# Strassen products for the second product of both feed-forward blocks

## The edit

The second product of each block takes four feature tiles at a time (4 groups in the first block with 6 tiles left over, 7 in the second with 4 left over), as two pairs. Tokens are cut in two halves of 256, the features of a pair in the even and the odd tile, and the columns in two halves of 512. The 2 x 2 product is formed in Winograd's variant of Strassen's scheme: seven products of 256 tokens, 512 columns, in place of eight.

For it VectorE forms four combinations of 256 columns from the two feature tiles (`f_sum`, in the place of the gain row, which is now loaded late), and all seven pieces are split into high and low. GpSimd forms four sums of raw weights in place. The four raw pieces of a group are loaded into the raw slots and one more in the first block, and into `acc` in the second. The seven parts (128 x 1024 each) are split as chunks of their own; a chunk takes the slot that is freed first. A product's bank is drained with a sign into one quarter of the output, and is then added to by a later product (bank u by four, l by two, c by one). The parts' low halves are all VectorE's; of the up chunks of the second block all but the first four go to GpSimd. An entry of PRODUCTS names the weights' part, the piece of the features, the bank, the quarter of the output and the sign; `sums` runs behind the split of b22 for t1, t3 and t2, and behind that of b21 for t4. The order is two feature tiles, seven products, two feature tiles; what is left over is done in the old way at the end.

```diff
-FFN1_GROUPS = groups_of(D_FF // P, [6, 6, 4, 6])
-FFN2_GROUPS = groups_of(D_FF2 // P, [6, 6, 5, 5, 5, 5])
+SEVEN = {1: 4, 2: 7}
+LAST = {1: D_FF // P - 4 * SEVEN[1], 2: D_FF2 // P - 4 * SEVEN[2]}
...
+PRODUCTS = [("b11", 0, "u", (0, 0), 1), ("t1", 3, "l", (1, 1), 1), ("t2", 5, "u", (0, 1), -1),
+            ("b22", 6, "l", (0, 1), 1), ("t3", 4, "u", (1, 1), -1), ("b21", 1, "c", (0, 0), 1),
+            ("t4", 2, "u", (1, 0), 1)]
+PARTS = {"b11": (0, 0), "b22": (1, 1), "b21": (1, 0), "t1": (0, 0), "t3": (0, 1), "t2": (1, 1), "t4": (1, 0)}
...
+    def by_seven(self, layer, g):
+        held = {part: self.next_chunk(f"down {layer}") for part in PARTS}
+        bank_of = {}
+        for q, (part, _, bank, (row, n), _) in enumerate(PRODUCTS):
+            for p in range(2):
+                t = self.t
+                self.t += 1
+                self.part_tile(t, ("part_out", layer, g, q, p), held[part], bank_of.get((bank, p)))
+                bank_of[bank, p] = t
+                to = layer, 2 * row + p, n
+                self.part_out(layer, q, p, t, self.written.get(to))
+                self.written[to] = t
+                if p == 1:
+                    self.freed[held[part]] = t
+                    self.bring(1)
+        self.turn_banks()
...
+        up(0, 4)
+        for g in range(1, SEVEN[layer]):
+            up(4 * g, 4 * g + 2)
+            self.by_seven(layer, g - 1)
+            up(4 * g + 2, 4 * g + 4)
+        t0, nt = 4 * SEVEN[layer], LAST[layer]
+        up(t0, t0 + 3)
+        self.by_seven(layer, SEVEN[layer] - 1)
+        self.late_gain(layer)
+        up(t0 + 3, t0 + nt)
+        self.last_up = self.t
+        self.exp_ln_tables()
+        rows = self.by_row(f"down {layer}", down_out, nt, src=("f", layer), tile_by_tile=True,
+                           late=(2, 3) if layer == 1 else (), begun=2 if layer == 1 else 4, once=True)
...
-ON_POOL = [n % 5 == 4 for n in range(len(CHUNKS))]
+ON_POOL = [c[1] not in PARTS and (n % 5 == 4 or c[0] == "up 2" and n not in GUESTS) for n, c in enumerate(CHUNKS)]
...
 class TensorProgram(Order):
...
+    def part_tile(self, t, key, n, behind):
+        k = self.k
+        _, layer, g, q, p = key
+        part = PRODUCTS[q][1]
+        hi, lo = (a.rearrange("p (k c) -> p k c", k=2) for a in k.halves_of(n))
+        if behind is None:
+            o = self.take_linear(t)
+        else:
+            self.wait_ge("lin_dve", k.dve_count[behind])
+            b = k.core_bank["tile", t] = k.core_bank["tile", behind]
+            self.ends[b] = [("lin_dve", k.dve_count[t])]
+            o = k.banks[b]
+        rows = slice(P * p, P * p + P)
+        for j in range(2):
+            pair = 2 * g + j
+            self.wait_ge("f_lo_made", f_count(layer, 2 * pair + 1))
+            self.chunk_ready(n)
+            in_hi, in_lo = (a[:, pair % 3, part, rows] for a in (k.f_hi, k.f_lo))
+            self.nc.tensor.matmul(o[:, :], in_hi, hi[:, j, :], start=(behind is None and j == 0), stop=False,
+                                  skip_group_check=True)
+            self.nc.tensor.matmul(o[:, :], in_lo, hi[:, j, :], start=False, stop=False, skip_group_check=True)
+            done = self.nc.tensor.matmul(o[:, :], in_hi, lo[:, j, :], start=False, stop=(j == 1),
+                                         skip_group_check=True)
+        done.then_inc(k.sem["lin_done"], 1)
...
 class ScalarProgram(Order):
...
+    def split_chunk(self, n, size, free):
+        if CHUNKS[n][1] in SUMS:
+            self.wait_ge("w_sum", sum_count(n))
+        else:
+            self.loaded(n)
+        if free is not None:
+            self.wait_ge("lin_done", free + 1)
+        if CHUNKS[n][1] in PARTS:
+            for j, raw in enumerate(k.raw_parts(n)):
+                done = self.act(k.halves_of(n)[0][:, HALVES[j]], raw, ACT.Copy)
+            done.then_inc(k.sem["w_hi"], 1)
+            return
...
 class VectorProgram(Order):
...
+    def f_low(self, layer, f):
...
+        if f % 2 == 0:
+            self.tt(of[1], even[0], even[1], ALU.subtract).then_inc(k.sem["f_comb"], 1)
+            self.wait_ge("f_hi_made", made)
+            self.tt(lo[:, 0, :], even[0], hi[:, 0, :].bitcast(F32), ALU.subtract).then_inc(low, 1)
+        else:
+            self.tt(of[0], even[1], odd[1], ALU.subtract).then_inc(k.sem["f_comb"], 1)
+            self.wait_ge("f_comb", done + 2)
+            self.tt(of[2], of[0], even[0], ALU.subtract).then_inc(k.sem["f_comb"], 1)
+            self.wait_ge("f_comb", done + 3)
+            self.tt(of[3], odd[0], of[2], ALU.add).then_inc(k.sem["f_comb"], 1)
+            self.wait_ge("f_hi_made", made - 1)
+            self.tt(lo[:, 1:3, :].rearrange("p a c -> p (a c)"), t, hi[:, 1:3, :].rearrange("p a c -> p (a c)").bitcast(F32),
+                    ALU.subtract).then_inc(low, 1)
+            self.wait_ge("f_hi_made", made)
+            self.tt(lo[:, 3:7, :].rearrange("p a c -> p (a c)"), k.f_sum[:, :],
+                    hi[:, 3:7, :].rearrange("p a c -> p (a c)").bitcast(F32), ALU.subtract).then_inc(low, 1)
...
+    def part_out(self, layer, q, p, t, before):
+        k = self.k
+        _, _, _, (row, n), sign = PRODUCTS[q]
+        a = (k.acc if layer == 1 else k.x1)[:, 2 * row + p, HALVES[n]]
+        o = self.bank("tile", t)[:, :]
+        self.wait_ge("lin_done", t + 1)
+        if before is None and layer == 1:
+            self.nc.vector.tensor_scalar(a, o, float(sign), None, ALU.mult).then_inc(k.sem["lin_dve"], 1)
+        else:
+            if before is not None:
+                self.wait_ge("lin_dve", k.dve_count[before])
+            self.tt(a, a, o, ALU.add if sign > 0 else ALU.subtract).then_inc(k.sem["lin_dve"], 1)
...
 class PoolProgram(Order):
...
+    def sums(self, n):
...
+        for kind in kinds:
...
+            for j in range(2):
+                out, a, b = {"t1": (x[j][:, low], x[j][:, low], x[j][:, high]),
+                             "t3": (x[j][:, high], x[j][:, high], y[j][:, high]),
+                             "t2": (y[j][:, high], x[j][:, low], y[j][:, high]),
+                             "t4": (y[j][:, low], y[j][:, high], y[j][:, low])}[kind]
+                self.nc.gpsimd.tensor_tensor(out, a, b, ALU.add).then_inc(made, 1)
```

More of the change, by code:

```diff
@@ L118, in catalogue @@
         by_column("up 1", "w_ffn_up", cols(P * f, P))
-    for t0, nt in FFN1_GROUPS:
-        for n in range(2):
-            by_row("down 1", "w_ffn_down", cols(512 * n, 512), P * t0, nt)
+    for g in range(SEVEN[1]):
+        by_seven("down 1", "w_ffn_down", 4 * g)
+    for n in range(2):
+        by_row("down 1", "w_ffn_down", cols(512 * n, 512), P * 4 * SEVEN[1], LAST[1])
     o = OFF2
@@ L131, in catalogue @@
     by_column("up 2", "w_ff1_2", cols(0, D_FF2))
-    for t0, nt in FFN2_GROUPS:
-        for n in range(2):
-            by_row("down 2", "w_ff2_2", cols(512 * n, 512), P * t0, nt)
+    for g in range(SEVEN[2]):
+        by_seven("down 2", "w_ff2_2", 4 * g)
+    for n in range(2):
+        by_row("down 2", "w_ff2_2", cols(512 * n, 512), P * 4 * SEVEN[2], LAST[2])
     return out
 CHUNKS = []
+RAWS = []
 def plan():
-    return CHUNKS
+    return RAWS
 _vec = [("norm_mix_pre", 8), ("norm_ffn_pre", 8), ("g_attn_2", 8), ("g_ffn_2", 8), ("gla_b_alpha", 4),
@@ L331, in og_of, with f_tile, raw, raw_parts @@
         return self.w_hi[:, OG_SLOTS[j // 2], at], self.w_lo[:, OG_SLOTS[j // 2], at]
+    def f_tile(self, layer, m):
+        slot, c = (2 * SEVEN[layer] + m // 3) % 3, S * (m % 3)
+        return tuple(a[:, slot, :, :].rearrange("p a c -> p (a c)")[:, c:c + S] for a in (self.f_hi, self.f_lo))
+    def raw(self, m):
+        slot = RAW_SLOT[m]
+        return self.w_raw[:, slot, :] if slot < NRAW else self.raw_more[:, :] if slot == NRAW else self.acc[:, slot - NRAW - 1, :]
+    def raw_parts(self, n):
+        odd, half = PARTS[CHUNKS[n][1]]
+        return [self.raw(RAW_OF[n][2 * odd + j])[:, HALVES[half]] for j in range(2)]
     def halves_of(self, n):
@@ L407, in residual_count, with in_pair, f_count, f_pair @@
     return 2 * i + n + 1 if stage == 1 else 2 * TT + 4 * i + 2 * n + 2
+def in_pair(layer, f):
+    return f < 4 * SEVEN[layer]
+def f_count(layer, f):
+    count = 0
+    for one in (1, 2):
+        for m in range(4 * SEVEN[one] + LAST[one]):
+            count += 2 if in_pair(one, m) and m % 2 else 1
+            if (one, m) == (layer, f):
+                return count
+def f_pair(layer, f):
+    return (layer - 1) * 2 * SEVEN[1] + f // 2
+def sum_count(n):
+    done = sum(c[1] in SUMS for c in CHUNKS[:n - list(PARTS).index(CHUNKS[n][1])])
+    return 2 * (done + SUMS.index(CHUNKS[n][1]) + 1)
 def finish(*steps):
@@ L771, in merge_phase, with up1, up2, ffn @@
         self.h_from = ("mixed",)
[L773 to L783, removed]
+    def up1(self, first, end):
+        for j in range(max(2 * first, AHEAD), 2 * end):
+            finish(self.by_column("up 1", self.up_out if j % 2 else self.gate_out, 1, f0=j // 2))
+    def up2(self, first, end):
```

(148 more changed lines are left out.)

162 lines of the change are left out of this document (87 added, 75 removed).

## The program it belongs to

```python
D_MODEL, SEQ, D_FF, D_FF_2 = 1024, 512, 2816, 4096

# first layer: x is 512 x 1024
proj = h @ w_in                       # then the gated-linear and the sparse attention, mixed
x = x + rms_norm(mixed @ w_out, norm_mix_post)
h = rms_norm(x, norm_ffn_pre)
f = (silu(h @ w_ffn_gate) * (h @ w_ffn_up)) @ w_ffn_down      # 512x1024 @ 1024x2816 (twice), 512x2816 @ 2816x1024
x = x + rms_norm(f, norm_ffn_post)

# second layer
...
x = x + concatenate([y_a, y_b, y_c]) @ w_out_2
h2 = _rmsnorm(x, g_ffn)
x = x + square(relu(h2 @ w_ff1)) @ w_ff2                       # 512x1024 @ 1024x4096, 512x4096 @ 4096x1024
# and a last rms norm with g_final
```

## Where the time went without the edit

| | us |
|---|---|
| median of 3 runs | 1540.15 |
| the profiled execution's own time | 1539.85 |
| its span in the profile | 1538.1 |
| PE busy (7194 matmuls) | 1478.4, 96% |
| DVE busy | 702.9, 46% |
| ACT busy | 623.9, 41% |
| POOL busy | 135.3, 9% |
| DMA | 135.01 MB, mean 88 GB/s |

### Profiler output for the unedited kernel

One profiled execution on the slowest core, in us unless ns is written; L12 is line 12 of the kernel. 1 busy time (PEld: TensorE's weight loads), 2 busy tenths in 40 slices (PEclk: granted clock), 3 DMA queues, 4 the chain that ended last, 5 costly groups with the idle time before them and its releaser, 6 DMA issues.

```text
span 1538.1 us, 17747 instructions
## 1 busy us (share of the span) xinstructions
PE 1478.4 (96%) x7194; PEld 1182.0 (77%) x7194; DVE 702.9 (46%) x1145; ACT 623.9 (41%) x1186; POOL 135.3 (9%) x74
## 2 busy tenths in 40 slices
PE   6999999999999899999999997999899999999998
PEld 5877777666677788888888886877668888888886
DVE  5445443546532654232333345587634533334343
ACT  7333332556433463221313235455665533133222
POOL 0101110110001201010100101010001001000100
PEclk9999999999999999999999998999999999999999
DMA  6332232011121614322323212232103323223221
GB/s 217 101 96 69 69 110 96 32 51 42 55 76 66 215 57 136 104 93 78 112 81 123 82 56 83 82 110 69 41 11 106 105 70 122 69 96 110 96 69 55
DMA packets 38273, 135.01 MB, mean 88 GB/s; under 512 B 4896, under 2 KB 5280, under 8 KB 37936
## 3 DMA queue, kind: packets, MB, share of 16 engines
q1 hardware_dynamic: 38192, 133.88, 26.4%
HBM read 131.76 MB, written 2.10 MB: 87 GB/s over the span
## 4 chain that ended last, share of the span: by engine, by line
PE 87%; DVE 5%; ACT 5%; DMA 1%; issue 1%; POOL 0%; SPq 0%; DVEq 0%; ACTq 0%
PE bank L1226 13%; PE bank L1227 12%; PE bank L1228 12%; PE bank L1278 9%; PE bank L1280 9%; PE bank L1279 9%; PE bank L1259 3%; PE bank L1261 3%; PE bank L1260 3%; PE bank L1467 1%; PE bank L1493 1%; PE bank L1245 1%; PE bank L1246 1%; PE bank L1247 1%; DVE w_lo L2038 1%
## 5 line engine op out<-in xcount | busy, mean ns | idle before, releaser
L1226 PE MATMUL bank<-h_hi,w_hi 128*128 128x512 f32 x848 | 334.3, 394 | 0.8 <-DVE cat L2495 0.7
L1592 ACT ACTIVATE w_hi<-w_raw 128x1024 fp32r<-128x1024 f32 (+2 forms) x227 | 229.8, 1033 | 250.7 <-PE bank L1280 192.6
L1227 PE MATMUL bank<-h_hi,w_lo 128*128 128x512 f32 x848 | 331.3, 391 | 0.0
L1228 PE MATMUL bank<-h_lo,w_hi 128*128 128x512 f32 x848 | 331.2, 391 | 0.0
L2038 DVE TENSOR_TENSOR w_lo<-w_raw,w_hi 128x1024 fp32r<-128x1024 f32 (+1 forms) x182 | 228.6, 1267 | 182.6 <-ACT w_hi L1592 182.6
L2537 POOL TENSOR_TENSOR w_lo<-w_raw,w_hi 128x1024 fp32r<-128x1024 f32 (+2 forms) x45 | 108.1, 2401 | 1066.4 <-ACT w_hi L1592 1066.4
L1226 PEld LDWEIGHTS bank<-h_hi,w_hi 128*128 128x128 f32 x848 | 160.1, 189 | 38.7 <-issue 5.4
L1228 PEld LDWEIGHTS bank<-h_lo,w_hi 128*128 128x128 f32 x848 | 159.8, 188 | 33.8
L1227 PEld LDWEIGHTS bank<-h_hi,w_lo 128*128 128x128 f32 x848 | 159.9, 189 | 32.1
L1278 PE MATMUL bank<-w_hi,f_hi 128*128 128x512 f32 x432 | 168.3, 390 | 0.0
L1279 PE MATMUL bank<-w_hi,f_lo 128*128 128x512 f32 x432 | 168.1, 389 | 0.0
(11 more groups left out here) (256 smaller groups left out, 2031.0 us busy)
## 6 DMA issues: line engine op xcount, KB each, us to landing
w_raw<-in_wstream SPq DMA_DIRECT2D x224, 512.0 KB, 3.3
x<-in_x SPq DMA_DIRECT2D x8, 512.0 KB, 6.7
w_k<-in_w_k SPq DMA_DIRECT2D x1, 2048.0 KB, 8.4
w_v<-in_w_v SPq DMA_DIRECT2D x1, 2048.0 KB, 8.8
w_raw<-in_wstream SPq DMA_DIRECT2D x8, 256.0 KB, 2.6
out<-acc SPq DMA_DIRECT2D x8, 256.0 KB, 2.1
w_raw<-in_wstream SPq DMA_DIRECT2D x2, 444.0 KB, 4.4
con<-in_constants SPq DMA_DIRECT2D x1, 712.0 KB, 10.6
```

The source lines that it names most:

```text
L1226: self.nc.tensor.matmul(o, hi[:, j, cols], in_hi[:, j, :], start=(j == 0), stop=False)
L1227: self.nc.tensor.matmul(o, lo[:, j, cols], in_hi[:, j, :], start=False, stop=False)
L1228: done = self.nc.tensor.matmul(o, hi[:, j, cols], in_lo[:, j, :], start=False, stop=(j == nk - 1))
L1592: return self.nc.scalar.activation(out, in_, function, **how)
```

## Forecast, written ahead of the run

The prediction took TensorE to bound the kernel where the change acts. From 1540.2 us it took 30 us for removed matmuls and added 8 us for local stalls, giving 1518 us, range 1509 to 1533.

## Measured

New time over old: 1.0048, so close to no change.

The changed kernel takes 1546.87 us (median of 4 runs, 1545.54 to 1549.62), beside 1539.06 us for the kernel before in the same session: a ratio of 1.0048, with a 95% interval of 1.0031 to 1.0065. It is slower by about 8 us. The profiled execution is the one of 1549.62 us; its span is 1547.8 us.

A forecast was written before the change was run, and what follows sets the result against it.

The forecast's parts named there:

- The removed work: Second product of both feed-forward blocks: 84 matmuls for 96 per group, 132 fewer, all on the path, 30 us off.
- The step that failed: Weights of the changed product: slots free one by one and sums are ready ahead of use; no time was added.
- The forecast local stall: Third product, reusing the first's bank behind an odd feature tile's VectorE work: 0 to 2 us per group, about 8 in all.
- VectorE's load: Second block: with added drains, splits and combinations VectorE reaches about 73% of a 41 us period, from 43%, and still fits.
- way to the other side: VectorE, behind ScalarE and GpSimd, falls behind every group; TensorE waits 3.5 us each, 38 in all, near 1548 us; slower 0.07.
- The chance for slower: Whole kernel: probability 0.07 that the change makes it slower, beside 0.88 for faster and 0.05 for within 0.3%.

## Afterwards

### Why the prediction was wrong

The forecast was 1518 us (1509 to 1533); the kernel takes 1546.87. What the time was made of, step by step:

**The removed work: right.** The forecast took 132 matmuls off at 0.227 us each, 30 us. The page shows 7062 matmuls for 7194. With both kinds of late load (below) taken away the kernel took 1512.99 us, 25.3 us under the kernel before in the same session. About 5 us of this arise before any changed product (in its profile the first block starts at 558.1 us, for 563.2), so some 20 of the 30 us were had.

**The step that failed, and the main cause: raw weight pieces that arrive late in the second block.** The forecast said that weight slots free one by one and the sums are ready ahead of use, and so put the loads at nothing. It looked at the slots of the split weights and not at the order in which the raw (unsplit) weights are loaded. The late loads made TensorE wait some 26 us (13 in the groups, and 12.6 more than before at the start), and the clock fell behind these waits. There are two such delays.

- Once per group, in four of the seven: the program issues loads strictly in the order of use. In the second block the raw weights of the changed product have a place of their own, the buffer `acc`. It was free, but their load stood behind the load of a chunk of the up product, whose raw slot GpSimd had not yet freed (it takes 2.4 us a chunk, and had stood idle 16.8 us for ScalarE before it). In one period, at 1361 to 1374 us, the loads went out at 1361.8 us, ScalarE waited 4.7 us for them, VectorE 5.8 us for ScalarE, and TensorE 3.0 us, at the seventh product of the group, for a drain that stood behind in VectorE's program. In all TensorE waited 13.7 us at seventh products. With only the order of these loads changed, 0.7 us were left and the time fell to 1529.58 us, under the kernel before (ratio 0.9933, 0.9911 to 0.9956).
- At the start: the first group's raw weights go to `acc` too, which is occupied until the last normalised tokens are turned (transposed). ScalarE, in program order, stood 16.75 us in front of their split, with the rounding of these tokens behind it, and TensorE stood 13.8 us (1.2 in the kernel before). Moving the split behind the rounding only moved the wait (11.1 us, for the features; 1549.21 us). Loading the first group into the raw slots instead, on top of the changed order, took it away and gave 1512.99 us (ratio 0.9826, 0.9806 to 0.9845).

Together the two edits are worth 33.9 us against the kernel of the change, more than the 30 us that the removed matmuls bring. That is the measured outcome: the gain was there, and late loads, with the slower clock behind them, took all of it and 8 us more.

**The granted clock added to it.** The stretch from the last matmul of the second layer's out product (in front of the second feed-forward block) to the end took 386.8 us for 359.2. Take from the latter 84 matmuls at 0.227 us (19.1) and add the 31.3 us of additional waits, and 371.4 us come out; some 15 us are left. In that stretch the mean granted clock was 0.95 where the kernel before had 1.00. Read closer, it was 0.60 from 1174 to 1190 us, which holds the long wait, 0.78 in the 10 us from 1190 on, and 0.83 in the 10 us behind the 3.0 us wait. Behind the wait of 2.7 us, which ends at 1329.2, it stayed at 1.00:

```profile
1174.00:1190.00 16.00, 2.25 (x14) 0.60 0.60 230
1190.00:1200.00 10.00, 10.00 (x70) 0.78 0.00 0
...
1330.00:1350.00 20.00, 20.00 (x90) 1.00 0.00 1
...
1360.00:1374.00 14.00, 11.01 (x49) 1.00 0.78 300
1374.00:1384.00 10.00, 10.00 (x37) 0.83 0.00 1
```

The columns are length, TensorE's busy time, clock, DMA share and GB/s; a mean between 0.5 and 1 is a mixture of the two levels, 1.2 and 2.4 GHz. With both late loads gone the same stretch took 349.2 us with a clock of 0.99, and by the same sum (340.1 + 5.3 of additional waits) only 3.8 us are left over. That the slow clock is all of the 15 us is an inference from these sums; no run held the clock alone. The Trainium skill (TensorE: Matmul & The Clock Gate, Why this matters for your kernels) says that a long enough gap of idle time between bursts of matmuls puts the engine back to its lower clock; the trace agrees, with 0.78 and 0.83 behind the waits of 13.8 and 3.0 us, and 1.00 behind that of 2.7.

Put together from these profiles: 30 us off for the matmuls, 8 off in front of the first block, 34 on for waits (31.3 in the second block, 2.4 in the first) and 15 on for the clock make 11 us more than before; the two profiled executions differ by 9.8 us.

**The forecast local stall: right in kind, place and size.** It was put at the third of the seven products, behind the work on an odd feature tile, at 0 to 2 us per group and 8 us in all. At the third product TensorE waited 5.1 us in the second block (3.3 in its first group, 0.4 in each of five others) and 2.4 us in the first block (0.8 in each of three groups), 7.5 us in all; only the 3.3 lie outside the 0 to 2. Changing the loads left the 5.1 us as they were. In the group with 3.3 us VectorE was at work on an odd tile and on a split nearly until it drained.

**VectorE's load: right, and not the reason.** The forecast had VectorE busy for 73% of a period in the second block; 1200 to 1300 us shows 74.3%. The forecast's way to the other side, near 1548 us, had VectorE, in program order behind ScalarE and GpSimd, falling behind in every group, at 3.5 us each. The time fits, and it names part of the path: in the period described above VectorE did stand behind ScalarE. But a late load stood at the head of that path. Such waits came in four groups of eleven, not in all, and the wait at the start and the slower clock made up the rest, so the fit of the time is in part luck. Too much work, or slower work beside GpSimd, was not the reason either: with GpSimd's sums cut to a sixteenth, VectorE's splits fell from 943 to 686 ns and the kernel still took 1548.97 us, with waits of 20.2 and 12.5 us. In front of the drain for the seventh product VectorE had itself been idle, waiting for ScalarE. The chance for slower, 0.07, was too low for a change in which all engines take part in program order.

**What was not forecast and helped.** The new kernel starts the first feed-forward block 8 us earlier than the one before (its first matmuls start at 555.2 us instead of 563.2), before any changed product. In the profiles of the runs made from it this start lies between 553.3 and 558.5, so 5 to 10 us is all that can be said. The diff also changes which slot a chunk takes, here the one freed first, and TensorE's waits in front of the block are 4.3 us shorter in sum: one for a split of 2.6 us is gone, and those for `h_lo` (the low halves of the block's input) went from 2.8 us to 0.5. This part was not tried alone.

### What to carry to other kernels

A buffer of its own makes a load early only if its issue is early too: in a queue that works in order, the load that waits for the slowest slot decides for all behind it. When a change gives a stage new places, write down for each load what it waits for and what stands in front of it in the queue, and do the same for the first group, where the place may still be in use. And when an engine that is 75% busy keeps TensorE waiting, look first whether it was working or idle just then: in front of the long waits in the groups it was idle, and following one of them back over three engines led to a load.

### What the runs showed of the hardware

VectorE's passes with two operands in SBUF became slower while GpSimd ran sums on SBUF: splits of 128x512 took 0.68 us at least, 943 ns on average and 1.8 us at most, and 686 ns on average when the sums were cut short; GpSimd's own sums of 128x512 took 1607 ns on average. Drains of the same size with one operand in PSUM stayed at 681 ns in the kernel of the change. The Trainium skill (SBUF — State Buffer, SBUF: two separate sides) says that VectorE with two SBUF inputs and GpSimd exclude each other for a whole instruction. The numbers fit that: a pass of 0.68 us held up by 1.1 us. It cost VectorE 25 us of time in the kernel of the change and TensorE next to nothing: with the sums cut short the time was 1548.97 us for 1546.87, and in the kernel without late loads 1510.64 for 1512.99, where the two intervals overlap.
